# Layer 1's down projection with split weights as the moving operand, and layer 0's output projection opened with three jobs

**Trace summary.** How to read it: one execution, slowest core, us unless ns; L and a number is a source line. 1 busy time by engine, 2 the same in 40 slices (tenths; PEclk the granted TensorE clock), 3 DMA queues, 4 the chain that set the end, 5 groups by cost and what they waited for, 6 DMA issues and landing times.

```text
span 852.5 us, 12055 instructions; the slowest of 8 cores (848.0 to 852.5 us)
## 1 busy us (share of the span) xinstructions
PE 830.0 (97%) x4641; PEld 713.6 (84%) x4641; DVE 547.5 (64%) x1012; ACT 349.1 (41%) x607; POOL 15.4 (2%) x17
## 2 busy tenths in 40 slices
PE   4999999999999999999999999999999999999998
PEld 3888788878888888888888888888877889999998
DVE  4589998979777777532777776535456865634521
ACT  6356778734444444211444443324223473311210
POOL 0000000000000000000000000000130000000000
PEclk9999999999999999999999999999999999999999
DMA  8342211224233334331233334422039748997961
GB/s 240 119 139 62 75 50 50 56 69 124 75 99 98 100 99 131 107 100 58 84 93 96 99 118 136 141 75 75 25 128 322 240 116 268 308 325 259 308 215 54
DMA packets 31976, 113.75 MB, mean 133 GB/s; under 512 B 5168, under 2 KB 5680, under 8 KB 31664
## 3 DMA queue, kind: packets, MB, share of 16 engines
q1 hardware_dynamic: 31920, 112.98, 42.3%
HBM read 111.22 MB, written 0.44 MB: 131 GB/s over the span
## 4 chain that ended last, share of the span: by engine, by line
PE 86%; DVE 8%; ACT 2%; DMA 2%; issue 1%; SPq 1%; DVEq 0%; ACTq 0%
PE psA L553 10%; PE psB L553 10%; PE psB L554 10%; PE psA L554 10%; PE psA L555 10%; PE psB L555 10%; PE psA L563 10%; PE psB L563 9%; DMA h<-in_x 1%; DVE w_lo L1407 1%; PE psC L646 1%; PE psC L647 1%; PE psD L657 1%; PE psC L595 1%; PE psA L657 1%
## 5 line engine op out<-in xcount | busy, mean ns | idle before, releaser
L969 ACT CAST w_hi<-raw 128x1024 fp32r<-128x1024 f32 (+1 forms) x92 | 101.1, 1100 | 111.2 <-PE psA L555 63.4
L1407 DVE TENSOR_TENSOR w_lo<-raw,w_hi 128x1024 fp32r<-128x1024 f32 (+1 forms) x92 | 119.6, 1300 | 4.2 <-ACT w_hi L969 4.0
L553 PE MATMUL psA<-in_hi,w_hi 128*128 128x512 f32 x280 | 111.5, 398 | 10.9 <-DVE w_lo L1631 8.4
L553 PE MATMUL psB<-in_hi,w_hi 128*128 128x512 f32 x280 | 110.9, 396 | 0.0
L555 PE MATMUL psA<-in_hi,w_lo 128*128 128x512 f32 x280 | 110.1, 393 | 0.0
L554 PE MATMUL psA<-in_lo,w_hi 128*128 128x512 f32 x280 | 110.0, 393 | 0.0
L554 PE MATMUL psB<-in_lo,w_hi 128*128 128x512 f32 x280 | 109.3, 390 | 0.0
L555 PE MATMUL psB<-in_hi,w_lo 128*128 128x512 f32 x280 | 109.3, 390 | 0.0
L1283 ACT ACTIVATE mix<-mix,vc 128x512 f32<-128x512 f32 (+1 forms) x88 | 48.8, 554 | 136.4 <-DVE mix L1450 80.6
L553 PEld LDWEIGHTS psA<-in_hi,w_hi 128*128 128x128 f32 x280 | 53.0, 189 | 21.6 <-DVE w_lo L1631 8.4
L555 PEld LDWEIGHTS psA<-in_hi,w_lo 128*128 128x128 f32 x280 | 53.1, 190 | 11.3
(11 more groups left out here) (274 smaller groups left out, 1411.2 us busy)
## 6 DMA issues: line engine op xcount, KB each, us to landing
raw<-in_w_up SPq DMA_DIRECT2D x88, 512.0 KB, 3.8
raw<-in_w_down SPq DMA_DIRECT2D x32, 704.0 KB, 5.9
raw<-in_w_in SPq DMA_DIRECT2D x34, 512.0 KB, 6.9
raw<-in_w_out SPq DMA_DIRECT2D x16, 512.0 KB, 4.3
raw<-in_w_gate SPq DMA_DIRECT2D x16, 512.0 KB, 6.4
h<-in_x SPq DMA_DIRECT2D x4, 512.0 KB, 9.2
mix<-in_w_proj SPq DMA_DIRECT2D x2, 1024.0 KB, 7.4
mix<-mix SPq DMA_DIRECT2D x20, 64.0 KB, 2.0
```

The costliest lines, as they stand in the source:

```text
L553: nc.tensor.matmul(out, hi_w, hi, start=first, stop=False)
L969: nc.scalar.copy(w_hi[g % PARTS][:].rearrange("p k n -> p (k n)")[:, 0:n], raw[ring_of(l, s, k)][:, 0:n]).then_inc(hi_made[s].sem, 1)
L1407: nc.vector.tensor_tensor(w_lo[i][:].rearrange("p k n -> p (k n)")[:, 0:n], raw[ring_of(l, s, k)][:, 0:n], w_hi[i][:].rearrange("p k n -> ...
```

**Timings so far.**

| what | before |
|---|---|
| median of 3 runs | 854.26 us |
| profiled execution: its time / its span | 854.26 us / 852.5 us |
| spans of the eight cores | 848.0 to 852.5 us |
| mean granted clock by core | 0.996 (cores 1, 2, 5) to 1.000 (cores 3, 4) |
| PE busy | 830.0 us, 97% |
| DVE busy | 547.5 us, 64% |
| ACT busy | 349.1 us, 41% |
| chain that ended last | PE 86%, DVE 8%, ACT 2%, DMA 2% |
| making the low part of a weight tile (L1407, DVE, mean) | 1300 ns |
| making its high part (L969, ACT, mean) | 1100 ns |
| DMA from 730 to 832 us | 283 GB/s, busy share 85.3% |

**Reference program.**

```python
a = rmsnorm(h); z = a @ w_in                      # 1024 -> 2304
o_attn = bidir_gqa(rope(norm(q)), rope(norm(k)), v)
o_conv = gb * dwconv3(gc * u)
h = h + concat(rmsnorm(o_attn), rmsnorm(o_conv)) @ w_out
f = dwconv3(rmsnorm(h) @ w_up)                    # 1024 -> 5632
g, up = split(f)
h = h + (silu(g) * up) @ w_down                   # 2816 -> 1024
h = h + sigmoid(h @ w_ple_gate) * (p @ w_ple_proj)
```

**Change tried.** Layer 1's down projection no longer waits for a half: it is done per tile of 128 hidden features. The activation tile (128 x 108) is split into high and low parts and stands in the array, and the split weights (128 x 1024 for that tile) move past it, 512 columns at a time: six float32r matmuls per tile, accumulated over all 22 tiles in both banks of D as 108 rows x 1024 features. Tile n's six follow the up jobs of tile n+2. At the end the sum is copied out, turned back by eight transposes and added to the residual. The weights come as 128 x 1024 strips, gathered from eight tiles with 512-byte pieces; ACT makes their high and DVE their low part. All eight small projections of p (C) are done between the last down steps, and not between the gate jobs.

In layer 0 the output projection opens with three jobs (A, B, A again in its other bank), the later ones rotate over three places, and some low parts, norms and square-making steps of DVE and ACT change their order.

```diff
+                def down_own(n):
+                    pe.wait_ge(act_lo_made.sem, act_lo_made.done(l, n))
+                    pe.wait_ge(down_lo_made, n + 1)
+                    hi, lo = down_hi[n % DOWN_SLOTS], down_lo[n % DOWN_SLOTS]
+                    for i, (act_part, w) in enumerate(((act_own_hi, hi), (act_own_hi, lo), (act_own_lo, hi))):
+                        for c in (slice(0, T), slice(T, 2 * T)):
+                            mm = nc.tensor.matmul(ps["D"][0:W_OWN, c], act_part[:, n, :], w[:, c],
+                                                  start=n == 0 and i == 0, stop=n == FF_TILES - 1 and i == 2)
+                    mm.then_inc(down_done, 1)
...
+                    for n in range(1, FF_TILES):
                         for s in "AB":
-                            ready(s, l, AT_DOWN[f] + i)
-                            down_pieces(f, s, AT_DOWN[f] + i, range(HALF))
+                            in_job(s, l, use_of_up(l, n))
+                        if n >= DOWN_LAG:
+                            down_own(n - DOWN_LAG)
...
+                if l:
+                    down_own(FF_TILES - 2)
+                    pe.wait_ge(proj_in.sem, proj_in.done(l, 0))
+                    for m in range(4):
+                        proj_job(m)
+                    down_own(FF_TILES - 1)
+                    for m in range(4, KT):
+                        proj_job(m)
+                    turn_down()
...
+            def down_load(n):
+                for sem, at in used(1, own_load_of_down(n)):
+                    sp.wait_ge(sem, at)
+                f, kt = divmod(n, HALF)
+                tiles = slice((HALVES + f) * KT, (HALVES + f + 1) * KT)
+                sp.dma_start(down_raw(n).rearrange("p (m c) -> p m c", c=P),
+                             w_down[tiles, :, kt * P:(kt + 1) * P].rearrange("m p c -> p m c")
+                             ).then_inc(raw_in[own_load_of_down(n) % RING[1]], 16)
...
+                def down_high(n):
+                    act.wait_ge(*loaded(l, own_load_of_down(n)))
+                    if n >= DOWN_SLOTS:
+                        act.wait_ge(down_done, n - DOWN_SLOTS + 1)
+                    nc.scalar.copy(down_hi[n % DOWN_SLOTS][:], down_raw(n)).then_inc(down_hi_made, 1)
...
+                def down_low(n):
+                    dve.wait_ge(down_hi_made, n + 1)
+                    nc.vector.tensor_tensor(down_lo[n % DOWN_SLOTS][:], down_raw(n), down_hi[n % DOWN_SLOTS][:].bitcast(F32),
+                                            ALU.subtract).then_inc(down_lo_made, 1)
...
+                        gated_up = up_out[1][:, 0:n_own]
+                        nc.vector.tensor_tensor(gated_up, up_out[0][:, 0:n_own], gated_up, ALU.mult).then_inc(product.sem, 1)
+                        if l:
+                            down_low(n)
...
+                    dve.wait_ge(down_done, FF_TILES)
+                    nc.vector.tensor_copy(down_out[0:W_OWN, T:2 * T], ps["D"][0:W_OWN, T:2 * T]).then_inc(down_taken[1], 1)
+                    for n in range(KT // 2):
+                        two = h_own[:, 2 * n:2 * n + 2, :].rearrange("p m t -> p (m t)")
+                        dve.wait_ge(down_turned, n + 1)
+                        nc.vector.tensor_tensor(two, turned_down(n), two, ALU.add).then_inc(h_done.sem, 1)
```

The opening of layer 0's output projection, and the drains of DVE before it:

```diff
                 if l == 0:
+                    third = ("A", AT_OUT + 1)
+                    def all_open(n):
+                        for s, k in (("A", AT_OUT), ("B", AT_OUT), third):
+                            out_pieces(s, k, (n,), first=(s, k) == ("A", AT_OUT))
...
+                    pe.wait_ge(lo_made["A"].sem, lo_made["A"].done(l, AT_OUT + 1))
+                    out_pieces(*third, range(4))
+                    all_open(4)
                     attn_sums()
-                    both(4)
+                    all_open(5)
                     factor_spread(l, F_ATTN[l], "C", n_own)
-                    both(5)
                     conv_sums()
-                    both(6)
+                    out_pieces("A", AT_OUT, (6, 7), first=True)
                     factor_spread(l, F_CONV[l], "D", n_own)
-                    both(7)
+                    out_pieces("B", AT_OUT, (6, 7))
+                    out_pieces(*third, (6, 7))
...
                         if n + 1 == UNITS[l]:
-                            mixer_low(0)
-                            mixer_low(1)
+                            for i in range(N_LOW_FIRST):
+                                mixer_low(i)
...
                 if l == 0:
-                    for i in range(N_LOW_FIRST - 1, 5):
-                        mixer_low(i)
+                    mixer_low(3)
+                    w_low(l, 20)
+                    mixer_low(4)
```

More of the change, by code:

```diff
@@ L87 @@
 JOBS = 2 * N_USES
+AT_GATE = (AT_PLE, AT_UP[0] + FF_TILES)
+DOWN_LAG, DOWN_SLOTS = 2, 3
 PARTS = 3
@@ L140, in slot_of, with use_of_up, own_load, own_load_of_down @@
     return "AB"[g % 2], g // 2
+def use_of_up(l, n):
+    return AT_UP[n // HALF] + n % HALF if l == 0 else AT_UP[0] + n
+def own_load(s, k):
+    g = 2 * k + (s == "B")
+    if k >= AT_GATE[1]:
+        return g + FF_TILES
+    return g + max(0, k - AT_UP[0])
+def own_load_of_down(n):
+    return 2 * AT_UP[0] + 3 * n + 2
 def weight_tiles_of(g):
@@ L243, in trunk_program @@
         with ExitStack() as win:
-            act_own = sb("act_own", [P, FF_TILES, W_OWN], F32, win)
+            act_own_hi = sb("act_own_hi", [P, FF_TILES, W_OWN], F32R, win)
+            act_own_lo = sb("act_own_lo", [P, FF_TILES, W_OWN], F32R, win)
+            sb("down_to_64_bytes", [P, 16], F32, win)
+            down_hi = [sb(f"down_hi{i}", [P, KT * P], F32R, win) for i in range(DOWN_SLOTS)]
+            down_lo = [sb(f"down_lo{i}", [P, KT * P], F32R, win) for i in range(DOWN_SLOTS)]
+            down_out = sb("down_out", [P, KT * P], F32, win)
         act_hi, act_lo = sb("act_hi", [P, HALF, T], F32R), sb("act_lo", [P, HALF, T], F32R)
@@ L303, in trunk_program @@
         proj_done, p_gated = event("proj_done", 8), event("p_gated", 8)
+        down_hi_made, down_lo_made, down_done, down_turned = (
+            ctx.enter_context(nc.semaphore(n)) for n in ("down_hi_made", "down_lo_made", "down_done", "down_turned"))
+        down_taken = [ctx.enter_context(nc.semaphore(f"down_taken{i}")) for i in range(2)]
         proj_hi_made, proj_lo_made = (ctx.enter_context(nc.semaphore(n)) for n in ("proj_hi_made", "proj_lo_made"))
@@ L422, in ended_within, with load_no, loaded, raw_loaded @@
             return ENDS[l][n] if l else []
+        def load_no(l, s, k):
+            return own_load(s, k) if l else 2 * k + (s == "B")
         def ring_of(l, s, k):
-            return (2 * k + (s == "B")) % RING[l]
-        def raw_loaded(l, s, k):
-            i, use = ring_of(l, s, k), (2 * k + (s == "B")) // RING[l]
+            return load_no(l, s, k) % RING[l]
+        def loaded(l, g):
+            i, use = g % RING[l], g // RING[l]
             before = len(range(i, JOBS, RING[0])) if l and i < RING[0] else 0
             return raw_in[i], 16 * (before + use + 1)
-        def raw_used(l, s, k):
-            g = 2 * k + (s == "B") - RING[l]
-            if l == 0:
-                return [lo_made[slot_of(g)[0]]], [(0, slot_of(g)[1])]
+        def raw_loaded(l, s, k):
+            return loaded(l, load_no(l, s, k))
+        def down_raw(n):
+            return raw[own_load_of_down(n) % RING[1]][:, 0:KT * P]
+        def proj_of(l, m):
+            if l == 0:
+                return ps["CD"[m % 2]][:, 0:T]
+            of = T * (m // 4) + W_OWN * (m % 4)
+            return ps["C"][:, of:of + W_OWN]
+        def turned_down(n):
+            of = (T, T, 0, T)[n]
+            return ps["ABDD"[n]][:, of:of + 2 * W_OWN]
+        own_slots = {own_load(s, k): (s, k) for k in range(AT_GATE[1] + 4) for s in "AB"}
+        def used(l, load):
+            g = load - RING[l]
+            if l == 0:
+                return [(lo_made[slot_of(g)[0]].sem, lo_made[slot_of(g)[0]].done(0, slot_of(g)[1]))]
+            if g >= 0 and g in own_slots:
+                s, k = own_slots[g]
+                return [(job_done[s].sem, job_done[s].done(1, k))]
             if g >= 0:
-                return [job_done[slot_of(g)[0]]], [(1, slot_of(g)[1])]
-            i = ring_of(l, s, k)
+                return [(down_lo_made, (g - own_load_of_down(0)) // 3 + 1)]
+            i = load % RING[1]
             if i < RING[0]:
-                last = slot_of(range(i, JOBS, RING[0])[-1])
-                return [lo_made[last[0]]], [(0, last[1])]
-            return [job_done["A"], job_done["B"]], [(0, N_USES - 1)] * 2
+                s, k = slot_of(range(i, JOBS, RING[0])[-1])
+                return [(lo_made[s].sem, lo_made[s].done(0, k))]
+            return [(job_done[s].sem, job_done[s].done(0, N_USES - 1)) for s in "AB"]
         block = ctx.enter_context(nc.Block())
@@ L515, in _ @@
                     sp.dma_start(p_raw, p_all).then_inc(p_in.sem, 16)
```

(113 more changed lines are left out.)

90 lines of the change are left out of this document (33 added, 57 removed).

**Forecast.** It took the matrix engine (PE), issued without a gap through layer 1's MLP, to bound the kernel there. 854.3 - 5.5 (layer 1's MLP) - 2.5 (layer 0's wait and lower clock) = 846.3 us, range 839 to 856 us.

**Outcome.** Change in run time: -0.25%.

The changed kernel takes 851.99 us (median; before 853.86 us in the same series): ratio 0.9975, with a 95% interval of 0.9964 to 0.9985. By the ratio that is 0.25% or 2.1 us faster; the forecast was 8.0 us, from 854.3 to 846.3 us. In some executions of nearly every series the cores of one die or of both ran long at a lower mean clock, and the ratios leave these out: 17 of 20 executions remain of the changed kernel here, and 2 of 5 of the kernel with the down change alone that ran beside it. The profiled execution of the changed kernel took 850.44 us; its slowest core has a span of 848.6 us (before 852.5 us).

A forecast was written before the change was run, and what follows sets the result against it.

The forecast's parts named there:

- the MLP then gains about 5.5 us: Layer 1's MLP: 39.3 us of down jobs become 30.4 us of matmuls, less what is given back; gain about 5.5 us.
- 3.5 us had been allowed: Layer 1, given back: transposes and copy about 1.5 us, last tile 1 us, pace of the loop 1 us.
- A tie: Layer 1's new loop: PE needs 4.95 us per tile and DVE about 4.9 us; 1 us allowed for it.
- The strongest way to the other side: Layer 1's loop: slow 512-byte loads, or DVE and ACT needing 5.5 us per tile; the time is about 860 us.
- low parts made earlier and a third job to fill with should take most of this away: 2.5 us: Layer 0's output projection: most of PE's 2.0 us wait and the 1.8 us of lower clock go; gain 2.5 us.
- The clock behind a wait: Layer 0: after PE's 2.0 us wait the clock is lower for some 3.7 us, costing 1.8 us more.

**Why the prediction was wrong.**

It forecast 8.0 us less, from 854.3 to 846.3 us: 5.5 us from layer 1's down projection and 2.5 us from the new opening of layer 0's output projection. The kernel became faster by 2.1 us, to 851.99 us. The first part held, at 7.1 us; the second had the wrong sign.

**The main cause of the outcome.** The reordered opening of layer 0's output projection makes PE wait 2.7 us for VectorE's last low part at the start of layer 0's up jobs, on all eight cores, and on some the clock then falls. With the opening the stretch from the first up to the first gate matmul takes 363.5 to 366.8 us by core, without it 360.4 us. Side by side on one chip, the kernel with the down change alone took 0.9910 of the time before and the whole change 0.9976: 846.5 (from two executions) against 852.1 us. With the seven additions of squares in these drains cut to 2 columns and PE's order untouched the wait was gone, and the ratio 0.9883, on a chip where the down change alone had 0.9893.

**Layer 1: "the MLP then gains about 5.5 us". Right, a little small.** The down projection was to become six float32r matmuls over 512 columns per tile in place of eight float32 ones over 108 columns, 132 in place of 176 in all. The six matmuls of a tile cost 1.38 us, 30.4 us in all, as forecast from the spacing in layer 0; the old down jobs took 39.3 us. Given back were 0.56 us of waiting ahead of the first down step and 0.9 us for the transposes, where 3.5 us had been allowed; the stretch gained 7.1 us in the end (3.8 us up to the first gate matmul, with the small projections now inside it, 3.1 us among the gate jobs that lost them, and 0.2 us after them).

**"A tie" between PE's 4.95 us and DVE's 4.9 us per tile in layer 1's new loop. Close, and PE's.** The period measured 4.96 us, and DVE (VectorE) waited 4.9 us in all for PE, 0.2 us per tile, so it needed about 4.7 us. The items that the prediction named for DVE add up to some 4.6 us by the rows of before (drains and product 0.27 us each, and the small low part taken as the same), not to 4.9 us.

**The strongest way to the other side, loads in 512-byte pieces or DVE taking over the loop at 5.5 us per tile. It did not come, but the loads had little to spare.** PE never waited for a load in the loop. From 725 to 830 us the changed kernel's DMA moved 295 GB/s, with 18863 - 941 = 17922 packets of 512 bytes up to 2 KB, where before moved 279 GB/s from 714 to 832 us with none of that size. The Trainium skill, "DMA: Bandwidth & Descriptors", section Specifications, gives 512 bytes as the smallest transfer for line rate. The trace agrees in that the loop was not slowed, but the rate per busy time did fall: the DMA queue of the loads was busy 96.0% of these 105 us for 295 GB/s, and 84.5% of the 118 us before for 279 GB/s. From 736 to 816 us the changed kernel's DMA was busy 95 to 99% of every 10 us at 277 to 308 GB/s, under the 318 GB/s that the loop asks for on average; before moved 332 and 350 GB/s in two such stretches at 98 and 97%. No run shows whether the small pieces are the reason, or how much longer the loop could have kept its pace.

**Layer 0: "low parts made earlier and a third job to fill with should take most of this away: 2.5 us". This is the step that failed.** The opening was changed from two jobs side by side to three. PE waits in the opening of that projection for VectorE's low parts of the mixed tiles; low parts are what is left of an operand when its high part is taken off. This wait did shrink, from 2.0 to 1.4 us, and the clock no longer fell behind it: output projection to first up matmul went from 49.8 to 51.3 us (by core) to 49.7 to 49.8 us. On cores whose clock had not fallen before (49.8 us) nothing was gained, and on the others 1.5 us, where the prediction had put the lower clock at 1.8 us. What the step left out is the other engine: the eight drains that follow are a chain on VectorE that ends with the last low part of the MLP's input. VectorE on core 3 of the kernel before, a core with the clock full here (its output projection began at 165.13):

```profile
180.71 0.69 DVE L1913 TENSOR_TENSOR conv_out<-psA,mix 128x512 f32<-128x512 f32 x1 [2.19 <-PE psA L555]
...
215.09 0.69 DVE L1913 TENSOR_TENSOR conv_out<-psB,mix 128x512 f32<-128x512 f32 x1 [0.41 <-PE psB L555]
...
218.49 0.75 DVE L1396 SCALAR_TENSOR_TENSOR in_lo<-h,vc,in_hi 128x512 fp32r<-128x512 f32 x1 [0.79 <-ACT in_hi L1268]
```

and on core 4 of the changed kernel (its output projection began at 164.65):

```profile
182.48 0.69 DVE L2047 TENSOR_TENSOR conv_out<-psA,mix 128x512 f32<-128x512 f32 x1 [1.06 <-PE psA L631]
183.46 0.69 DVE L2051 TENSOR_TENSOR conv_in<-psA,mix 128x512 f32<-128x512 f32 x1 [0.29 <-ACT mix L1099]
184.41 1.22 DVE L1537 TENSOR_TENSOR w_lo<-raw,w_hi 128x1024 fp32r<-128x1024 f32 x1 [0.26 <-ACT w_hi L1084]
...
217.96 0.68 DVE L2047 TENSOR_TENSOR conv_out<-psB,mix 128x512 f32<-128x512 f32 x1
...
221.35 0.75 DVE L1526 SCALAR_TENSOR_TENSOR in_lo<-h,vc,in_hi 128x512 fp32r<-128x512 f32 x1 [0.79 <-ACT in_hi L1383]
```

Before, the chain starts 15.6 us into the projection and ends (218.49 + 0.75) 54.1 us into it. PE reached the piece that needs it at 219.65, 54.5 us in: 0.4 us of slack, and the last drain still waited 0.41 us for PE. With three jobs open, the two norm factors, and with them the first drain, come behind more of PE's work: the chain starts 17.8 us in. It has grown as well, by 1.1 us: with a weight's low part moved forward inside the first drain, DVE waits there for ACT three times, 0.29 and 0.26 us as shown and 0.79 us for the first high part of the MLP's input, which that low part had hidden. It ends 57.5 us in, and its last drain waits for PE no more. PE, with the third job's work already done, is ready for the last piece at about 219.4, 54.8 us in and no sooner than before, and waits. Work was moved ahead of a chain that had almost no slack (0.4 us), and the chain was made to start later. That VectorE's work is what ends last is shown by the kernel with the shortened sums; how the 3.4 us divide into the later start and the growth is read from these two timelines alone.

**The clock behind a wait.** The prediction priced a 2 us wait and the lower clock behind it at 3.8 us. The new wait costs 3.1 us on cores 0, 1, 5 and 6 of the profiled execution, whose clock stayed at 1.00 behind it, 4.4 us on core 2 and 6.3 us on cores 3, 4 and 7, whose clock fell. The time is that of the slowest core, and which cores are hit differs from execution to execution. The two profiled executions make the gain look larger than it is: their slowest spans differ by 3.9 us and the means over their cores by 3.4 us (850.4 and 847.0 us). Over the nine comparable executions of before and the eight of the changed kernel that ran side by side, the mean over the cores went from 849.7 to 847.3 us and the slowest core from 851.9 to 849.9 us, 2.4 and 2.0 us.

**A smaller loss of the same kind, which the prediction did not have.** The new order of the sine products in layer 1 makes PE wait 1.88 us for the queries' low part, where before its longest wait there was 1.16 us, and layer 1's stretch from its first matmul to its output projection went from 59.1 us to 59.4 us on three cores (3, 4 and 7) and to 60.7 to 60.8 us on five. On these five the granted clock falls to 0.50 for some 3 us behind the wait, on the other three it stays at 1.00. The down change alone, with the old order, has 59.1 us on every core. On the chip with the clock of 0.81, two kernels that differ in the order of norms and sine products alone took 47.8 and 48.1 us from layer 1's first matmul over the core's own window to its output projection; what the wait costs at full clock is read from the traces.

**What to carry to other kernels.**

Before PE's order is changed to fill a wait, follow the drains of the same stage to the next point where PE needs their last result: here they ended 0.4 us before it, and nothing that made PE ready sooner could bring more than that. Ask also whether the new order makes that chain start later. Where one change has two parts, sum them per stage and per core; a stage that becomes longer shows at once which part to leave out (the down change alone brought about 7 us: 7.7 by the ratio, of which the 95% interval leaves 5.2 to 10.2, and 7.1 by the stretches, in place of 2.1). A wait that is moved can cost more in its new place, since the clock may fall behind it.

**What the runs showed of the hardware.**

- One and the same wait of 2.7 us was followed by matmuls at the lower clock level on four cores and not on the other four: layer 0's MLP took 363.5 us on four cores of one execution, 364.8 us on one and 366.7 us on three. In both profiled executions of the changed kernel the cores with the long stretch at 0.50 in layer 0 (some 6 us; three cores of one execution and two of the other) are just those whose clock stayed at 1.00 behind the later wait of 1.88 us in layer 1; all eleven others fell there. Before, a 2.0 us wait in the output projection made the clock fall on cores 0, 1, 2, 5, 6 and 7 (51.3 us) and not on 3 and 4 (49.8 us).
- On one of the chips the granted clock was 0.81 for some 160 us of layer 1 on all cores, with 1.00 before and after; busy time by stretch of the kernel with the down change alone, slowest core:

```profile
600.00:636.00 36.00, 36.00 (x152) 28.22 (x151) 19.64 (x29) 9.88 (x19) 11.00 (x7) 1.00 0.19 69
640.00:660.00 20.00, 20.00 (x110) 15.61 (x109) 10.12 (x25) 4.69 (x9) 0.00 (x0) 0.81 0.93 309
...
800.00:830.00 30.00, 30.00 (x233) 27.94 (x233) 20.95 (x55) 13.09 (x30) 0.00 (x0) 1.00 0.96 304
```

The kernel before took 875.3 us on that chip and 854.2 us on another, where the traces of the changed kernel and of the down change alone have 1.00 over the same stretch but for a few us behind a wait. A clock of 0.81 is neither of the two levels of 1.2 and 2.4 GHz. The Trainium skill, "TensorE: Matmul & The Clock Gate", section Seeing it yourself, tells of a peak-current limit at 13/16 of the clock, 0.81, that takes a die once three of its cores run dense matmuls and stays while the load lasts. The level agrees; the rule does not fit these runs, where all eight cores had PE busy 97% of the span and on one chip ran at a mean clock of 0.996 to 1.000, on the other at 1.00 for all but those 160 us and a few short stretches.
- A float32 matmul over only 108 columns took as long as a float32r one over 512: 1.79 us for eight, 0.22 us each, against 1.38 us for six, 0.23 us each. That is where the down change gains: 132 matmuls in place of 176, at nearly the same pace.
